# A hybrid decoder layer on eight cores: a new order ahead of the blocks, gate weights cast ahead, and the last half of the down projection by token tile

### What is the reference?

```python
z = x @ w_in + b_in                      # [ssm 512 | gMLP u, v 1024 | gate_a 1024 | gate_b 1024]
y_a, hT = s5_mixer(u_a, h0, ...)         # 32 groups, complex state of 64; y = gelu(Re(C h) + D u); y * sigmoid(y W + b)
u_b, v_b = split(gelu(z_b)); v_b = layer_norm(v_b)
y_b = u_b * spatial_mix(v_b)             # tril(W_s[h]) v + b[h] in chunks of 128 positions, 4 heads
merged = sigmoid(gate_a) * (y_a @ w_branch_a) + sigmoid(gate_b) * (y_b @ w_branch_b)
x1 = layer_norm(ALPHA * x + merged @ w_out + b_out)
ff = square(relu(x1 @ w_up + b_up)) @ w_down + b_down
ple = sigmoid(x1 @ w_ple_gate + b_ple_gate) * (p @ w_ple)
x2 = layer_norm(ALPHA * x1 + ff + ple)   # D = 1024, D_FF = 4096, PLE = 256
```

### What does the change do?

On the way into the blocks: the sample tile of `v` goes first (`V_ORDER`), the normalisation of `v` moves from VectorE to ScalarE, the bias rows of `v` from GpSimd to VectorE, the zero fills from GpSimd to ScalarE; the S5 steps, the mixing and the within-chunk tiles are reordered, the latter on two banks in turn; four rows of the second gate (`NEARLY` is 4) come early; loads of weights wait for those of `x`. On VectorE operations wait only for their predecessor in their own chain ("main" or "side"). `w_pg` is cast ahead and loaded in quarters; eight casts of `w_down` are issued behind the first LayerNorm's steps. In block 3 the second half of the down projection is done token tile by token tile from weights loaded whole (`wlast`, 4 MB).

```diff
-NEARLY = 3
+NEARLY = 4
...
+
+BANK_T = [7, 4] * 4 + [7, 4, 5, 6] * 2
+
+TURN_AT = {0: [0], 1: [1], 2: [2], 3: [3], 6: [4], 7: [5], 8: [6], 9: [7], 14: [8], 15: [9], 16: [10], 17: [11]}
 CHUNK_AT = {1: [0], 2: [1], 3: [2], 4: [3], 8: [4], 9: [5], 10: [6], 11: [7], 15: [8], 16: [9], 17: [10], 18: [11]}
+WIDEN_AT = {3: (1, 0), 4: (1, 1), 12: (2, 0), 13: (2, 1)}
+
+G_WITHIN = {0: [6, 7], 5: [8, 9, 10, 11], 10: [12, 13, 14, 15]}
+G_Y = {1: [4, 5], 2: [6, 7], 6: [8, 9], 7: [10, 11], 11: [12, 13], 12: [14, 15]}
+G_SAMPLE = {2: 1, 8: 2, 13: 3}
+G_WIDEN = {3: 2, 8: 3}
 
 GATE_ORDER = [(m, u) for m in range(4) for u in range(5)] + [(m, 0) for m in range(4, 8)] + [(m, u) for u in range(1, 5) for m in range(4, 8)]
+
+LAST = [(0, (1, 1)), (4, (1, 2)), (1, (1, 3)), (2, None), (3, None)]
 TILES = [[128] * 4, [128] * 4, [128] * 4, [128] * 4 + [16]]
...
-        behind = [{}, {4: (0, 0)}, {4: (0, 1)}, {1: (0, 2), 4: (0, 3)}, {1: (0, 4), 4: (1, 0)}, {1: (1, 1), 4: (1, 2)}, {1: (1, 3), 4: (1, 4)}, {}]
-    return [((i // 4, i % 4), d) for i, d in enumerate(behind)]
+        return [((i // 4, i % 4), d) for i, d in enumerate(behind)]
+    return [((0, 0), {4: (0, 0)}), ((0, 1), {1: (0, 1), 4: (0, 2)}), ((0, 2), {1: (0, 3), 4: (0, 4)}), ((0, 3), {1: (1, 4), 4: (1, 0)})]
 
...
     Wout = sb("Wout", DO, [128, 8, 1024], BF16)
...
     LTp = sb("LTp", RO, [128, 2, 4, 16, 32], BF16)
     LT = [sb(f"LT{i}", RO + 8192 + 2048 * i, [128, 8, 128], BF16) for i in range(2)]
...
     assert here[0] <= MO + 33024 and MO + 33024 <= 229344 - 16512
-    Wga = [sb("Wga0", RO, [128, 8, 512], BF16), sb("Wga1", SO + 8704, [128, 8, 512], BF16)]
+    Wga = [sb("Wga0", SO + 8704, [128, 8, 512], BF16), sb("Wga1", GO + 8192, [128, 8, 512], BF16)]
     Wglu = sb("Wglu", RO + 8192, [128, 4, 512], BF16)
...
 
+            def load_pg(i):
+
+                if i == 0:
+                    sp.wait_ge(cast_pg, 32)
+                sp.dma_start(out=Wpg[:, 2 * i:2 * i + 2, :], in_=wsc["w_pg"][256 * i:256 * i + 256, :].rearrange("(a p) n -> p a n", p=128)).then_inc(ld_wpg, 16)
+            load_x(1, 0)
+            load_pg(0)
+
...
-                    elif bi == 0 and cg == 5:
+                    if bi == 3 and 1 <= cg <= 4:
+                        if cg == 1:
+                            sp.wait_ge(pe_done, at("pe", "xt", 3, 7))
+                        sp.dma_start(out=wlast[:, 8 * cg - 8:8 * cg, :], in_=wsc["w_down"][1024 * cg - 1024:1024 * cg, 512:1024].rearrange("(a p) n -> p a n", p=128)).then_inc(ld_last, 16)
+
+                    if bi == 0 and cg in (0, 2, 3):
+                        load_x(1, {0: 1, 2: 2, 3: 3}[cg])
+                    elif bi == 0 and cg in (1, 4, 5):
+                        load_pg({1: 1, 4: 2, 5: 3}[cg])
+                    elif bi == 0 and cg == 6:
                         sp.dma_start(out=bpg, in_=dr["bc_bpg"]).then_inc(ld_bpg, 16)
...
@@ -449,51 +481,38 @@
...
-            pool.mark("zero")
+            pool.mark("ones")
+
+            g.wait_ge(ld_x[1], 16)
             load(Wu, "w_in", 0, ld_wu)
+            g.wait_ge(ld_x[2], 16)
             load(Wv, "w_in", 1024, ld_wv)
+            g.wait_ge(ld_wu, 16)
+            cast("w_up", 0, 1, cast_up)
+            g.wait_ge(ld_wv, 16)
+            cast("w_up", 1, 2, cast_up)
             load(Wub[:, :, 256:512], "w_in", 768, ld_wub2)
...
-                    g.wait_ge(dve_done, at("dve", "vnorm", n - 2))
+                if n == 2:
+                    g.wait_ge(act_done, at("act", "vs"))
+                elif n > 2:
+                    g.wait_ge(act_done, at("act", "vnorm", n - 2))
                 g.wait_ge(pool_done, pool.n)
                 pool(g.tensor_scalar(out=vrs[0:p, n % 2, 0:1], in0=vmv[0:p, n % 2, 1:2], scalar1=EPS, scalar2=None, op0=ALU.add).then_inc(pool_done, 1))
                 g.wait_ge(pool_done, pool.n)
                 pool(g.tensor_tensor(out=vrs[0:p, n % 2, 1:2], in0=vrs[0:p, n % 2, 0:1], in1=mhalf[0:p, 0:1], op=ALU.pow).then_inc(pool_done, 1))
...
                     cast("w_up", 2 + n // 2, 3 + n // 2, cast_up)
-                elif n < 14 and n % 2:
+                elif n < 8 and n % 2:
                     cast("w_down", n - 1, n + 1, cast_down)
...
             load(Wglu, "w_glu", 0, ld_wglu)
-            load(Wga[0], "w_in", 1536, ld_wga[0])
             g.wait_ge(act_done, at("act", "CAx", 3))
             load(Wpa, "w_pa", 0, ld_wpa)
+            g.wait_ge(pe_done, at("pe", "Ys", 3))
+            load(Wga[0], "w_in", 1536, ld_wga[0])
+            g.wait_ge(pe_done, at("pe", "gate", 5 * NEARLY - 1))
+            load(Wga[1], "w_in", 2048, ld_wga[1])
             g.wait_ge(dve_done, at("dve", "ns"))
-            g.wait_ge(pe_done, at("pe", "Ys", 3))
             g.wait_ge(out_st, 32)
             load(Wgb[1], "w_in", 3072, ld_wgb[1])
-            load(Wga[1], "w_in", 2048, ld_wga[1])
...
+            cast("w_pg", 0, 2, cast_pg)
             g.wait_ge(pe_done, at("pe", "Gs"))
...
             load_p(0)
...
                 if bi:
                     for c in range(4):
...
         def _(v):
 
+
+            chains = {"main": [], "side": []}
+            now = ["main"]
+
+            def ready(lag):
+                c = chains[now[0]]
+                if c:
+                    v.wait_ge(dve_done, c[-1 - lag])
+
+            def did(ins):
+                dve(ins)
+                chains[now[0]].append(dve.n)
+
+            def join():
+
+                for c in chains.values():
...
-            dve.mark("wsTb")
-            tt(Es, c_["ws00"], c_["sb"], ALU.mult)
-            tt(Es, Es, c_["bs0"], ALU.add)
+            def v_bias():
+
+                v.wait_ge(ld_bv, 16)
+                v.wait_ge(ld_id, 16)
+                for i in range(3):
+                    cp(vb3[i], bc_v)
+                    if i < 2:
+                        tt(bc_v, bc_v, vb3[i], ALU.subtract)
+                yield
+                for i in range(3):
+                    tt(vb3[i], vb3[i], ident[0:3, i:i + 1].to_broadcast([3, 512]), ALU.mult)
+                tt(vb3[0], vb3[0], vb3[1], ALU.add)
+                tt(vbias, vb3[0], vb3[2], ALU.add)
+                dve.mark("vbias")
...
             def tick(steps, k):
 
+                now[0] = "main"
...
                 v.wait_ge(act_done, at("act", "v", n))
                 stats(vst[0:p, n % 2, :], vg[n % 3][0:p, :])
+
+            def v_aggr(n):
+                p = 16 if n == 0 else 128
...
-                c0 = 8 * half
+                tick(s5, 2 if n < 13 else 1)
+                v_aggr(n)
+                tick(s5, 1)
+                if n == 11:
+                    mix_sample(0)
+            tick(s5, 100)
+
+            def mix(h, i):
+
                 v.wait_ge(pe_done, at("pe", "sgu", h, 1))
-                ps = psa[:, c0 * 128:c0 * 128 + 1024]
+                ps = psa[:, 1024 * i:1024 * i + 1024]
                 p3 = ps.rearrange("p (n r) -> p n r", n=8)
...
-                if h == 0:
-                    v.wait_ge(pe_done, at("pe", "sgus", 1))
-                if h == 2:
-                    v.wait_ge(pe_done, at("pe", "sgus", 3))
-                ts(sgs[:, h * 16:h * 16 + 16], PS[4][:, h * 16:h * 16 + 16], c_["sg"][:, h:h + 1], Es[:, h:h + 1], ALU.mult, ALU.add)
-                tt(vb[:, h, SEQ:TT], sgs[:, h * 16:h * 16 + 16], ub[h % 2][:, SEQ:TT], ALU.mult)
-                dve.mark("mixs", h)
-
-            tick(s5, 100)
-            v_norm(16)
+                half = slice(8 * i, 8 * i + 8)
+                tt(vb[:, h, 0:SEQ].rearrange("p (r n) -> p r n", r=128)[:, :, half], ps.rearrange("p (n r) -> p r n", n=8),
+                   ub[h % 2][:, 0:SEQ].rearrange("p (r n) -> p r n", r=128)[:, :, half], ALU.mult)
+                dve.mark("mix", h, i)
+
+            v_sample()
             mix(0, 0)
             mix(0, 1)
             skip(0)
+            skip(1)
             mix(1, 0)
-            skip(1)
+            skip(2)
+            skip(3)
             mix(1, 1)
-            skip(2)
-            mix_sample(0)
-            mix_sample(1)
-            skip(3)
-            tick(s5b, 6 + 7)
-            for q in range(4, 8):
...
             mix(2, 0)
+            mix_sample(2)
             mix(2, 1)
-            tick(s5b, 6)
             mix(3, 0)
+            skip(4)
+            skip(5)
             mix(3, 1)
-            mix_sample(2)
-            mix_sample(3)
...
             i = 0
             for m in range(NEARLY):
                 for u, (t0, n) in enumerate(UNITS):
                     v.wait_ge(act_done, at("act", "gate", i))
                     v.wait_ge(pe_done, at("pe", "b", m, u))
+                    if i == 15:
+                        v.wait_ge(act_done, at("act", "CAx", 3))
                     stt(mgB[m][:, t0:t0 + n], sig[i % 4][:, 0:n], 1.0, PS[2 + i % 2][:, 0:n], ALU.add, ALU.mult)
                     dve.mark("gated", i)
+                    tick(s5b, 2)
+                    for q in G_WITHIN.get(i, []):
+                        skip(q)
+                    tick(s5b, 2)
```

(193 more changed lines are left out.)

361 lines of the change are left out of this document (160 added, 201 removed).

### What did one profiled run look like?

How to read it: one execution, slowest core, us unless ns; L and a number is a source line. 1 busy time by engine, 2 the same in 40 slices (tenths; PEclk the granted TensorE clock), 3 DMA queues, 4 the chain that set the end, 5 groups by cost and what they waited for, 6 DMA issues and landing times.

```text
span 1137.9 us, 17922 instructions; the slowest of 8 cores (1129.8 to 1137.9 us)
## 1 busy us (share of the span) xinstructions
PE 975.3 (86%) x5746; PEld 489.8 (43%) x5746; DVE 734.0 (65%) x1143; ACT 290.5 (26%) x440; POOL 123.8 (11%) x169
## 2 busy tenths in 40 slices
PE   1489935757789999986999999999998999899991
PEld 0145422433445544642444444444443446674440
DVE  7888887658165465744585477864687855850448
ACT  0254442432452221332300133001330003440100
POOL 9004440000000000000010010100101000100003
PEclk9889976878899999988999999999999999999996
DMA  9958999950352900059624358234482333453211
GB/s 157 162 74 94 112 110 113 127 90 8 70 107 47 195 1 1 1 148 219 191 91 149 84 167 267 86 112 117 128 270 89 112 111 110 157 167 109 95 31 76
DMA packets 98560, 129.64 MB, mean 114 GB/s; under 512 B 7011, under 2 KB 88803, under 8 KB 97958
## 3 DMA queue, kind: packets, MB, share of 16 engines
q1 hardware_dynamic: 79894, 91.71, 26.2%
q0 software_dynamic: 18576, 36.78, 25.1%
HBM read 154.38 MB, written 25.54 MB: 158 GB/s over the span
## 4 chain that ended last, share of the span: by engine, by line
PE 63%; DVE 23%; issue 6%; DMA 4%; ACT 2%; SPq 1%; DVEq 1%; POOL 0%; ACTq 0%; POOLq 0%
PE psa L1364 40%; PE psb L1364 22%; DVE strm L554 4%; DVE hid L554 4%; DVE k L554 2%; DMA ring<-sc_w_up 2%; DVE lst L580 1%; DMA strm<-x_tok 1%; DVE strm L560 1%; DVE dd L560 1%; DVE psa L564 1%; DVE vb L554 1%; SPq L358 1%; PE psa L1695 1%; DVE strm L564 1%
## 5 line engine op out<-in xcount | busy, mean ns | idle before, releaser
L1364 PE MATMUL psa<-x1T,ring 128*128 128x512 bf16 (+1 forms) x1280 | 233.5, 341 | 15.9 <-DMA ring<-sc_w_up 9.4
L1364 PE MATMUL psb<-ring,hid 128*128 128x512 bf16 x1024 | 229.4, 379 | 0.0
L1364 PEld LDWEIGHTS psa<-x1T,ring 128*128 128x128 bf16 x1280 | 121.7, 98 | 127.2 <-issue 33.8
L1364 PEld LDWEIGHTS psb<-ring,hid 128*128 128x128 bf16 x1024 | 99.2, 98 | 118.6 <-issue 1.7
L554 DVE TENSOR_TENSOR hid<-rl 128x512 bf16<-128x512 f32 (+1 forms) x160 | 94.2, 589 | 74.4 <-ACT rl L1147 62.4
L1147 ACT ACTIVATE rl<-psa,cst 128x512 f32<-128x512 f32 (+1 forms) x160 | 97.1, 607 | 156.2 <-PE psa L1364 101.6
L1147 ACT ACTIVATE pgt<-pgt 128x512 f32<-128x512 f32 (+1 forms) x34 | 21.5, 631 | 314.4 <-DVE pgt L554 314.4
L1147 ACT ACTIVATE sig<-psa,bhalf 128x512 f32<-128x512 f32 (+1 forms) x100 | 60.4, 606 | 145.7 <-PE psa L1364 132.8
L554 DVE TENSOR_TENSOR pgt<-psa,bpg 128x512 f32<-128x512 f32 (+1 forms) x34 | 23.5, 691 | 89.7 <-PE psa L1364 88.9
L1364 PE MATMUL psa<-xJ,Wgb 128*128 128x512 bf16 (+1 forms) x320 | 67.0, 356 | 9.7 <-DVE vb L554 9.7
L1364 PE MATMUL psa<-xJ,Wub 128*128 128x512 bf16 (+1 forms) x160 | 39.7, 408 | 40.9 <-DMA xJ<-xT 31.1
(11 more groups left out here) (197 smaller groups left out, 1181.7 us busy)
## 6 DMA issues: line engine op xcount, KB each, us to landing
ring<-sc_w_up SPq DMA_DIRECT2D x128, 256.0 KB, 5.0
ring<-sc_w_down SPq DMA_DIRECT2D x128, 256.0 KB, 3.8
sc_w_up<-w_up POOLq DMA_DIRECT2D x8, 1024.0 KB, 42.0
sc_w_down<-w_down POOLq DMA_DIRECT2D x16, 512.0 KB, 39.8
strm<-x_tok SPq DMA_DIRECT2D x16, 512.0 KB, 7.8
o_y<-strm SPq DMA_DIRECT2D x16, 512.0 KB, 5.8
xJ<-xT POOLq DMA_DIRECT2D x3, 1024.0 KB, 25.7
Wgb<-w_in POOLq DMA_DIRECT2D x2, 1024.0 KB, 36.7
```

What stands on the lines that cost most here:

```text
L1364: return t.matmul(out, lhsT=lhsT, rhs=rhs, start=start, stop=stop, **kw)
```

### How long did it take before?

| | |
|---|---|
| median of 3 runs (lowest, highest) | 1141.28 us (1139.19, 1141.48) |
| the profiled execution's own time | 1139.41 us |
| its span (slowest core; the eight are 1129.8 to 1137.9) | 1137.9 us |
| mean granted clock of the cores | 0.934 to 0.941 |
| TensorE, VectorE, ScalarE, GpSimd busy | 975.3, 734.0, 290.5, 123.8 us |
| chain of waits, by engine | TensorE 63%, VectorE 23%, issue 6%, DMA 4% |
| TensorE idle, by what ended it, 0 to 340 us | xJ from xT 31.1, T 17.4, vb 21.0, LTp 12.9, ub 9.8 us |
| the same, 340 us to the end | ring from sc_w_up 9.4, rl 4.8, strm 4.6 us |

### Did it help?

Change in run time: -5.3%.

The changed kernel takes 1080.75 us (median of 4 runs, 1078.98 to 1082.28) against 1141.38 us: a ratio of 0.9471 with a 95% interval of 0.9451 to 0.9492, or about 60 us less. The forecast was 1107 us, 1084 to 1131. Medians of a few runs include executions in which some cores ran at a lower granted clock; ratios and landmarks leave them out.

A forecast was written before the change was run, and what follows sets the result against it. TensorE was taken as nearly always busy from about 340 to 1105 us, so time could only come from the phase ahead and the tail. With block start zero, 1141 - 18 - 16 = 1107 us, 8 in 10 between 1084 and 1131.

The forecast's parts named there:

- The phase ahead: Before about 340 us, where TensorE is idle for long: moved work and new order were to save 18 us, the least certain term.
- a third of TensorE's idle time: Of TensorE's 58 us idle between 150 and 300 us, a third was expected back, 18 us, clock included.
- order: Ahead of the gates: two banks in turn (VectorE had waited 9.5 us), last mixing closer to its inputs, fourth early gate row.
- the net of the moved operations: VectorE gives 16 normalisations of v (8.7 us) to ScalarE and takes over ten bias operations (6 us): small net.
- The block start: Quartered, precast gate weights relieve the ring waits, but eight casts of `w_down` go out beside them: counted as zero.
- the danger of 35 us: Slow side: moved casts, 12 MB beside the ring's traffic, could starve TensorE around 500 to 580 us for 35 us; 1160 us.
- The tail: Behind the last product: last half by token tile leaves about 12 of some 32 us, saving 20, net 16 us.
- TensorE ends at 1104.9 us: End of the kernel before: TensorE was taken to finish then, with VectorE still working to 1137 us on five token tiles.
- The wait for the first tile's bank: In the tail: the last half's first tile waits for the gate branch just before it and its bank, about 3.5 us.
- The fourth row of early gates: In the phase ahead: a fourth row of early gates fills idle TensorE; no size of its own, within the 18 us.

### Why was the prediction wrong?

The sign was right, the size was not: 34 us were forecast and 60 came, 57.9 of them in the spans of the profiled executions. Two terms were too small and one too large. The main cause of what was measured is that VectorE's way to the first early gate got 38 us shorter, and that the weights of that gate now land in time.

**The phase ahead: 18 us forecast, 38.0 measured. The step that failed is its size, a third of TensorE's idle time.** The forecast itself said that VectorE bounds the stretch, but it did not add up what leaves VectorE's path. Between the last product of v and the first early gate VectorE was busy 72.4 us before and 49.9 after, and idle 21.2 and 12.4. Three edits of the changed kernel show parts of it. With the 16 normalisations of v back on VectorE the kernel lost 8.0 us, and the first early gate came 7.2 us later. With the third CA table and two within-chunk tiles ahead of the last mixings again it lost 10.5 us, the gate 11.6; 8.1 us of VectorE's waiting for the eviction of T came back with them. With every VectorE operation waiting for the one before it again it lost 7.3 us, the gate 3.9. All three together lost 33.0 us and moved the first early gate from 205.1 to 232.5 us, of 243.1 in the kernel before: 27.4 of the 38.0 us. The forecast had the reordering only as part of "order", and left out the two chains of waits, by which a VectorE operation no longer waits for one of the other chain just before it. Whether it was wrong to call the net of the moved operations small is open: the ten bias operations that VectorE took over run from 66.8 to 73.2 us, 6.4 us as estimated, but no run has them back on GpSimd. The remaining 10.6 us at the first early gate were not tested one by one. With the three parts undone the last product of v starts at 149.1 us, as in the kernel before, so they lie in the order of work behind it. Some 3 of them are plain to see: TensorE begins the gate now when the last mixing but one is done, 3 us before VectorE ends the last, where before it began behind VectorE's very last step at 242.8 us.

**A second limit stood right behind the first, and the forecast did not look for it.** The weights of the second gate are loaded on GpSimd's queue, behind the casts of `w_down`. In the kernel before they landed at 232.7 us, 10 us before they were used. With the casts in their old places and all else changed, VectorE was done at the same time as in the changed kernel, but TensorE stood 24.6 us for those weights, the first early gate came at 226.7 us, and the whole kernel, its block 0 included, lost 27.8 us. In the kernel before with the casts and the gate weights alone changed, that gate stayed at 243.3 us: the weights had landed at 203 us and nobody could use them. So the casts alone win nothing at that gate and all the rest alone wins 16.4 us; together they win 38.

**The block start: 0 forecast, 10.5 us measured. The step that failed is that casts of `w_down` go out beside the ring of block 0.** The last of them is issued at 409 us and none takes longer than 43.0 us to land, so all are done by 452 us, before the block starts at 457 us; the danger of 35 us was none for that reason. The forecast also held that time could only come from ahead of 340 us and from the tail, yet TensorE was busy only 60.0 of the 69.4 us of this stretch. Its waits for the ring fell from 9.4 to 1.0 us. In the kernel before they fall together with the casting load of the embedding gate's weights, 2 MB, issued at 512.4 us and landed 24.3 us later. With that load, the casts and the x tiles of block 1 put back the waits were 10.2 us again, and in the kernel before with all of these changed block 0 shrank from 69.4 to 60.2 us. No cast of `w_down` was in flight in block 0 in any of these four kernels. What is left is the load in quarters or the order of the x tiles; which of the two frees the ring is not shown.

**The tail: 16 us forecast, 5.9 measured. The step that failed is "TensorE ends at 1104.9 us".** That is where the chain of waits leaves TensorE. The timeline has products until 1113.7 us. From the right end, 24.2 us of tail became 12.7, as forecast for what remains (12 us): 11.5 us saved, not 20. The wait for the first tile's bank was seen ahead at 3.5 us and was 4.2; the 32 products behind it took 1.7 us more than 32 elsewhere (8.75 and 7.08 us), with a granted clock of 0.50 from 1026 to 1028 us after the idle time.

**The fourth row of early gates** filled idle time as forecast, but its gain was lost: with three rows the kernel took 1079.4 us (ratio 0.9451, against 0.9471, not told apart). With four rows VectorE comes to the first x tile 16 us after its load is issued instead of 26, and waited 10.2 us for it, TensorE 7.1 us behind it. With the casts and the gate weights as before, VectorE also came to it after 16 us and did not wait. That points to the cast of the embedding gate's weights, issued just ahead of that load, as the other part of the wait; it was not tested alone.

### What carries over to other kernels?

When one engine bounds a stretch, add up what leaves its path up to the next product that waits for it, deferred work and waits between independent operations as well as moved operations, and count nearly all of it (the three edits put back 27.4 us); then find the next limit, above all what is queued for the same product on a DMA queue, since that is where the gain stops. Read an engine's end from its timeline, never from where the chain of waits leaves it. Transfers that nothing needs yet belong behind those that something does, and where they are moved to, look what they now stand in front of.

### What did the runs show of the hardware?

On VectorE a wait for the operation just before costs time even where that operation is on the same engine: 0.69 us of statistics and then a multiplication are 0.79 us from start to start with the wait and 0.60 us without, and in the whole kernel the waits cost 7.3 us. The Trainium skill, VectorE: DVE Perf Modes, section The DRAIN you can't avoid, says of eight copies in a row that a semaphore after each costs nothing extra; here, between operations that do not depend on each other, it did, and the measurement decides.

A load that GpSimd's queue issues lands later the more was issued ahead of it: the same 1 MB of gate weights took 32.9 and 39.4 us to land with eight casts of `w_down` issued ahead of it, and 62.5 and 70.8 us with fourteen. The Trainium skill, DMA: Bandwidth & Descriptors, section Two DMAs through the same engine are not ordered, says that descriptors of one queue of one engine start in order; by that rule such a load cannot start ahead of the casts, and the landing times agree. No run here tells this order apart from the mere sharing of the DMA engines with the casts.
